# Attention on one core: where the score chunks of the block two ahead stand among the turns and values

### Which function is being tuned?

```python
for i in range(S // Q_BLOCK):                 # 16 blocks of 128 queries
    s = einsum(q[block i], k[: end of block i]) * scale    # scores, causal
    p = softmax(where(mask, s, NEG_INF))
    # diff: a = p[first map] - lam * p[second map];  fox: a = p
    out[block i] = einsum(a, v[: end of block i])
```

### Which lines change?

The slots of the score chunks are rounded down to even counts, so that chunks come two together; the last slot still takes all that are left. The steps, their number, the buffers and the waits of each step are the same.

```diff
             for x, step in enumerate(mine):
                 steps.append(step)
-                steps += ahead[len(ahead) * x // len(mine):len(ahead) * (x + 1) // len(mine)]
+                begin, end = (len(ahead) * y // len(mine) // 2 * 2 if y < len(mine) else len(ahead) for y in (x, x + 1))
+                steps += ahead[begin:end]
             return steps
```

### What did one profiled run look like?

The page is one execution under the profiler, slowest core; times in us unless marked ns, Lnnn a source line. Parts: engine busy times, 40 slices in busy tenths (PEclk is TensorE's granted clock), DMA queues, the critical chain, the costliest instruction groups (busy, mean ns, idle before and its releaser), DMA issues. The chain is left out here.

```text
span 3374.9 us, 43114 instructions
## 1 busy us (share of the span) xinstructions
PE 2918.1 (86%) x13535; PEld 2035.0 (60%) x13537; DVE 1213.2 (36%) x2830; ACT 914.9 (27%) x1637; POOL 218.6 (6%) x315
## 2 busy tenths in 40 slices
PE   5779999995999999999959985888989899899960
PEld 2457778884777789989858863444444344444430
DVE  2432322112888866755745554000000000000016
ACT  2321211111666654544434430000000000011114
POOL 0011110000000000000000000000101010011011
PEclk9889999997999999999979986999999899999985
DMA  8412223225333322322032324656455656553436
GB/s 291 168 64 100 87 94 106 101 103 155 89 95 100 85 71 79 93 72 83 11 100 101 111 104 183 243 204 250 190 206 202 246 206 237 203 199 133 178 130 237
DMA packets 128817, 481.78 MB, mean 143 GB/s; under 512 B 18236, under 2 KB 34652, under 8 KB 115104
## 3 DMA queue, kind: packets, MB, share of 16 engines
q1 hardware_dynamic: 103088, 381.18, 32.3%
q0 software_dynamic: 23472, 90.35, 7.3%
q10 hardware_dynamic: 2112, 8.39, 0.6%
HBM read 388.03 MB, written 91.83 MB: 142 GB/s over the span
## 5 line engine op out<-in xcount | busy, mean ns | idle before, releaser
L413 PE MATMUL prj_acc<-h_hi,prj_w_hi 128*128 128x512 f32 x800 | 329.8, 412 | 40.2 <-DVE prj_w_lo L590 30.4
L1606 PE MATMUL ex_yp<-ex_weights,ex_hidT 128*128 x752 | 358.3, 632 | 1.7 <-DVE ex_hidT L1675 1.7
L1582 PE MATMUL ex_gp<-ex_weights,ex_xT 128*128 x752 | 332.3, 595 | 1.8 <-ACT ex_xT L1640 1.8
L1589 PE MATMUL ex_up<-ex_weights,ex_xT 128*128 x752 | 330.5, 592 | 0.0
L413 PE MATMUL prj_acc<-h_hi,prj_w_lo 128*128 128x512 f32 x800 | 314.0, 393 | 0.0
L413 PE MATMUL prj_acc<-h_lo,prj_w_hi 128*128 128x512 f32 x800 | 313.4, 392 | 0.0
L872 PEld LDWEIGHTS fox_value<-unit_v,fox_probT 128*128 128x128 f32 x2176 | 271.3, 192 | 16.3 <-ACT fox_probT L902 6.1
L872 PE MATMUL fox_value<-unit_v,fox_probT 128*128 128x64 f32 x2176 | 276.4, 270 | 3.0 <-ACT fox_probT L902 2.6
L1606 PEld LDWEIGHTS ex_yp<-ex_weights,ex_hidT 128*128 128x128 f32 x752 | 151.2, 207 | 176.6 <-issue 176.6
L1582 PEld LDWEIGHTS ex_gp<-ex_weights,ex_xT 128*128 128x128 f32 x752 | 143.3, 191 | 182.3 <-issue 182.3
L1589 PEld LDWEIGHTS ex_up<-ex_weights,ex_xT 128*128 128x128 f32 x752 | 139.8, 191 | 157.8 <-issue 157.8
(11 more groups left out here) (261 smaller groups left out, 4248.4 us busy)
## 6 DMA issues: line engine op xcount, KB each, us to landing
ex_weights<-in_w_gate SPq DMA_DIRECT2D x32, 2048.0 KB, 12.8
ex_weights<-in_w_up SPq DMA_DIRECT2D x32, 2048.0 KB, 18.2
ex_weights<-in_w_down SPq DMA_DIRECT2D x32, 2048.0 KB, 8.8
mod_w_ada<-in_w_ada SPq DMA_DIRECT2D x12, 2048.0 KB, 7.8
cb_y<-y_d POOLq DMA_DIRECT2D x32, 512.0 KB, 4.5
prj_w_raw<-in_w_in POOLq DMA_DIRECT2D x24, 512.0 KB, 4.5
unit_q_hi<-q_hi_d SPq DMA_DIRECT2D x32, 384.0 KB, 4.6
unit_q_lo<-q_lo_d SPq DMA_DIRECT2D x32, 384.0 KB, 5.2
```

The costliest lines, as they stand in the source:

```text
L413: mm = pe.matmul(bank, a_[:, k, :], b_[:, k, rhs_cols], start=(k == 0 and a_ is w_hi[w] and b_ is h_hi), stop=(k == KT - 1 and a_ is w_lo[w]))
L1582: mm = pe.matmul(gp[:, :], xT[:, k, :], weight(slot, W_GATE, F, k, 0, F), start=(k == 0), stop=(k == KT - 1))
L1589: mm = pe.matmul(up[:, :], xT[:, k, :], weight(slot, W_UP, F, k, 0, F), start=(k == 0), stop=(k == KT - 1))
L1606: mm = pe.matmul(yp[h][:, :], hidT[:, k, :], weight(slot, W_DOWN, D, k, h * BANK, BANK), start=(k == 0), stop=(k == FT - 1))
```

### What were the times without the change?

| what | before |
|---|---|
| median of 3 runs | 3367.64 us (3358.88 to 3373.94) |
| profiled execution: its own time is its span | 3374.9 us |
| TensorE matmuls busy, whole span | 2918.1 us (86%) |
| VectorE / ScalarE busy, whole span | 1213.2 us (36%) / 914.9 us (27%) |
| TensorE / VectorE / ScalarE busy, 1300 to 1706 us (fox, 406 us) | 400.67 / 259.90 / 189.28 us |
| the same, 1165 to 1300 us (end of diff, start of fox, 135 us) | 128.02 / 97.65 / 71.30 us |
| the same, 1050 to 1100 us (diff, 50 us) | 48.69 / 46.11 / 33.14 us |

### What was expected?

The prediction took TensorE to bound attention, with VectorE nearly as full in diff. Waits of 6 us less 3 us for fewer switches gave about 3 us more than 3367.64 us: 3370 us, range 3354 to 3386 us.

### What happened to the run time?

The edit cost 0.86% of the run time.

The kernel became slower. It took 3399.47 us (median of 4 runs, 3396.85 to 3402.51) against 3370.79 us of the kernel before (4 runs, 3358.88 to 3375.95). The ratio is 1.0086, with a 95% interval of 1.0061 to 1.0110, so about 29 us more.

The account below looks back on a forecast made before the run.

Parts of the forecast that it names:

- lost cover: In diff, a block's first value has one score chunk fewer ahead, about 0.5 us less time for ScalarE's copy.
- fewer switches between score matmuls and the rest: On TensorE in attention, 0.01 us saved for each of about 320 second chunks, some 3 us.
- waits grow by 6 us: In diff, TensorE's waits were to grow by half of the 12.8 us that score weight loads waited for VectorE.
- fox has hardly any idle time to gain: In fox attention, TensorE was taken as nearly full, busy 400.67 of 406 us, so no added waits were priced.
- VectorE has room for the bursts: In fox, VectorE, busy 259.90 of 406 us, was to take two score chunks arriving at once; no added time priced.
- The way to the other side: In attention, a real 0.08 us for each of 320 pairs saves 26 us; faster by over 0.5% had chance 0.13.

### Why was the prediction wrong?

The prediction was 3370 us with a range of 3354 to 3386 us. The measured 3399.47 us lies outside it.

**The main cause.** The paired order takes the score chunks away from between turns and their values, most of all in the smallest blocks. A value then reaches TensorE before ScalarE or VectorE has copied its turned probabilities out of PSUM, and TensorE waits. Late values, which is TensorE's time lost ahead of such values, cost 15.7 us of attention before and 47.2 us after, 31.5 of the 32.9 us that attention lost. Putting the pairs ahead of the value instead of behind it, in the same slots, took late values to 19.9 us and the ratio from 1.0086 to 1.0026. Placing chunks singly one place later, without rounding them into pairs, cost at least as much as the change (ratio 1.0085, attention 964.0 us against 954.8 us).

Not all late values are lost cover. The table splits them, from the start times, by the work that TensorE has between a turn and its value, in all of attention; the slower running at 1.2 GHz is not split off here.

| order | late values with under 1.5 us of work between | with 1.5 us or more |
|---|---|---|
| before | 8.8 us | 16.8 us |
| after | 27.4 us | 26.1 us |
| each pair where its first chunk had stood | 7.7 us | 29.9 us |
| the pair ahead of the value | 13.7 us | 15.5 us |

Two thirds of the growth, 18.6 us, lie at values with little cover. The other third, 9.3 us, lies at values that still had 1.5 us or more, so there the copies themselves came later. With each pair where its first chunk had stood, the first kind did not grow at all, the second did, and 11.7 of the 32.9 us of attention stayed.

**The step that fewer switches between score matmuls and the rest are worth only some 3 us.** That they are worth little held, and not even the 3 us can be seen. In fox blocks 6 and 7 the change makes three pairs of six single chunks, and hardly anything is late in either order. The time over the matmuls' own was 0.02 us a block before and 0.03 and 0.01 us after. The change joins 256 chunks and not 320, as 48 pairs stood in the old order already. The 0.08 us by which a lone chunk seems longer is only where its start is drawn: two 512-wide chunks in a pair run at 0.23 us a matmul behind a first chunk of 0.54 us.

**The step that waits grow by 6 us, half of the 12.8 us that weight loads of scores had waited for VectorE.** This is the step that failed. The prediction named the lost cover, for diff alone, and then priced it by the row of another wait. That row did grow about as forecast, from 15.7 to 23.0 us over all of diff, but late scores hardly rose (28.9 to 31.4 us). The waits that grew are those of values for their copies, by 31.5 us. The chain to price was turn, copy, value. In block 1 of a fox unit the turns and a chunk filled the 1.05 us from the start of the turns to the value. Without it the value waited 0.97 us for its copy.

**The step that fox has hardly any idle time to gain and that VectorE has room for the bursts.** VectorE did have room, yet fox lost 21.2 of the 32.9 us. That TensorE was full there (400.67 of 406 us) meant that its cover was just enough, not that it was safe. In fox block 4 of each unit the time over the matmuls' own went from 0.05 to 1.07 us, though hardly anything had been waited for before.

**Left out: the clock.** A quarter of the loss, 8.2 us by an estimate from the start times, is TensorE's granted clock. Behind the longer pauses in the small blocks at a unit's start it stood longer at the 1.2 GHz level: within attention 43.3 us before and 66.6 us after. With the old order in blocks 0 to 2 and the pairs in the other thirteen (ratio 1.0035) it stood there 38.7 us, and 17.4 us of attention came back, of which about 9 are the clock.

**The way to the other side, 3342 us if each of 320 pairs saved 0.08 us.** This did not occur, and no run supports it.

**What it was not.** The copies often stand behind an exponential in ScalarE's queue. Holding the exponentials back until after ScalarE's next copy saved 4.8 us of attention on the paired order and 5.5 us on the old one, so that this queue costs both alike; with it in both, paired and old order still differ by 33.6 us of attention. On the paired order late values fell from 47.2 to 28.9 us, but late turns and scores together rose by 13.4 us, which fits that the diff combine on VectorE needs those exponentials. The Trainium skill, "PSUM — Partial Sum Buffer", section "Engine vs sequencer instructions", says that ScalarE's queue is strictly first in, first out. The trace agrees: in block 1 of a fox unit the copy at 1367.09 us came only after an exponential that had waited 1.49 us.

**What stays open.** With each pair where its first chunk had stood (ratio 1.0022), or ahead of the value, 12 to 13 us of attention remain. In diff, with the pair ahead of the value, scores wait 15.7 us for VectorE instead of 5.3 us before, which fits the bursts. With the pairs at their first chunk's place, late values are the larger part (31.9 us against 15.7), and their growth lies at values that still have 1.5 us or more of cover. Why their copies come later, by bursts at VectorE or by the new place of the exponentials, no run shows. A pair moved ahead of its value is also earlier at VectorE, so that run does not separate lost cover from lateness in the large blocks.

### What carries over to other kernels?

In an interleaved order, filler work between a producer and its consumer is cover for a round trip through another engine. Before moving it, price that round trip from the rows (turn, copy, value), block by block, and the smallest blocks first. A stretch in which the bound engine hardly waits may be one whose cover is only just enough. When one wait is taken away, look in the same trace for the wait that takes its place, as the held-back exponentials showed.

### What did the runs show of the hardware?

TensorE's clock fell behind small added pauses in a stretch already sparse. The kernel before had such falls too: at the starts of the seven units behind the first, the clock stood at 1.2 GHz four times, 20.5 us in all, and after the change five times, 40.9 us in all. The windows view, columns as above, start of the second diff unit before, where the clock stayed at its full 2.4 GHz:

```profile
922.00:926.00 4.00, 2.52 (x17) 1.77 (x16) 2.87 (x16) 2.67 (x10) 0.00 (x0) 1.00 0.26 86
926.00:929.00 3.00, 2.16 (x12) 1.41 (x12) 2.59 (x9) 2.06 (x7) 0.00 (x0) 1.00 0.16 41
```

The same after:

```profile
924.00:928.00 4.00, 2.39 (x16) 1.63 (x14) 2.49 (x14) 2.23 (x9) 0.00 (x0) 0.92 0.24 82
928.00:931.00 3.00, 2.24 (x10) 1.53 (x9) 1.57 (x6) 1.57 (x5) 0.00 (x0) 0.50 0.33 105
931.00:934.00 3.00, 3.00 (x12) 1.96 (x12) 2.33 (x7) 0.57 (x1) 0.00 (x0) 0.50 0.12 34
```

After a value that waited 0.36 us for its copy, behind a turn that had waited 1.25 us, the clock fell at about 927.4 us and stayed at 1.2 GHz until 934.2 us, even while TensorE was full again from 931 us. A busy figure of 3.00 of 3.00 us there hides that the matmuls ran at half speed. The Trainium skill, "TensorE: Matmul & The Clock Gate", section "What's actually happening", says that the clock is set by how busy TensorE has been recently, with 1.2 GHz as its idle level; this trace agrees in that the fall came behind the added pauses.
